# Delta stage of a gated DeltaNet layer: 16x16 diagonal blocks inverted on GpSimd, three doubling levels in place of seven, the next item's front ahead

### What does this kernel compute?

```python
    lmat = jnp.einsum('bhnid,bhnjd->bhnij', kb, k) * decay * strict
    amat = lmat + jnp.eye(C, dtype=jnp.float32)
    u = lax.linalg.triangular_solve(amat, vb, left_side=True, lower=True, unit_diagonal=True)
    w = lax.linalg.triangular_solve(amat, kb * jnp.exp(gc)[..., None], left_side=True, lower=True, unit_diagonal=True)
    qk = jnp.einsum('bhnid,bhnjd->bhnij', q, k) * decay

    def step(S, xs):
        qn, kn, un, wn, gn, qkn = xs
        v_new = un - jnp.einsum('bhck,bhkv->bhcv', wn, S)
        o = (jnp.einsum('bhck,bhkv->bhcv', qn * jnp.exp(gn)[..., None], S)
             + jnp.einsum('bhij,bhjv->bhiv', qkn, v_new))
        ...
```

### What was edited?

The block size of the inverse starts at 16. `lower` of an item goes to memory, its 32 diagonal blocks of 16x16 come back with one block on each of 32 partitions (four loads), GpSimd solves them row by row in 31 operations that depend on one another, the result goes through memory again, and one VectorE operation spreads it over the block diagonal. Three levels (16, 32, 64) follow. The front of an item (transposes and gram of k, norms, `lower`, k_beta, k_end) stands within the item before, and its k projection two items ahead; buffers that live across items are doubled. Loops are unrolled, scalars and taps are read in place, and constants are made in the conditioning stage. Fill counts change.

```diff
-FILLS = (6, 4, 6, 3, 3, 8, 5, 5)
-LEVELS = 7
+BASE = 16
+NB = P // BASE
+FIRST_LEVEL = 4
+LEVELS = 3
+ROW = BASE * QW + BASE
+FILL_Q, FILL_K, FILL_MID, FILL_NEXT, FILL_W, FILL_V, FILL_S = 6, 12, 5, 4, 6, 5, 4
...
+            def fetch_base(i):
+                sp.wait_ge(lower_done, i + 1)
+                after(low_loaded, 16 * QT * i)
+                sp.dma_start(low_rows[0:P * QW].rearrange("(p w) -> p w", p=P), lower[i % 2][:]).then_inc(low_stored, 16)
+                sp.wait_ge(low_stored, 16 * (i + 1))
+                after(base_made, i)
+                blocks = low_rows.rearrange("(n m) -> n m", n=NB)[:, 0:BASE * QW].rearrange("n (c t r) -> n c t r", c=BASE, t=QT)
+                for t in range(QT):
+                    sp.dma_start(base_l[t * NB:(t + 1) * NB], blocks[:, :, t, 0:BASE]).then_inc(low_loaded, 16)
+
+            def spread_base(i):
+                sp.wait_ge(base_made, i + 1)
+                after(base_loaded, 16 * i)
+                sp.dma_start(base_rows.rearrange("(q m) -> q m", q=QT * NB), base_t[:].rearrange("q r c -> q (r c)")).then_inc(base_stored, 16)
+                sp.wait_ge(base_stored, 16 * (i + 1))
+                after(inv_made, i)
+                sp.dma_start(base_b[:], base_rows.rearrange("(t n r c) -> (n r) t c", t=QT, n=NB, r=BASE)).then_inc(base_loaded, 16)
...
+            for i in range(ITEMS):
+                if i + 2 < H:
+                    load_pieces(i + 2, 2, SPLIT_PIECES)
+                elif i + 2 < ITEMS:
+                    load_splits(i + 2)
...
+                if i + 1 < ITEMS:
+                    fetch_base(i + 1)
+                if i + 2 < ITEMS:
+                    load_cum(i + 2)
+                if i >= 1:
+                    store(i - 1)
+                if i + 1 < ITEMS:
+                    spread_base(i + 1)
...
+            def invert_base(i):
+                pool.wait_ge(low_loaded, 16 * QT * (i + 1))
+                after(base_stored, 16 * i)
+                n = steps * i
+                nc.gpsimd.tensor_scalar(base_t[:], base_l[:].rearrange("q c r -> q r c"), -1.0, 1.0, ALU.mult, ALU.mult).then_inc(base_step, 1)
+                for j in range(1, BASE - 1):
+                    rows, cols = BASE - 1 - j, j
+                    new = base_u[:, 0:rows * cols].rearrange("q (r c) -> q r c", c=cols)
+                    n += 1
+                    pool.wait_ge(base_step, n)
+                    nc.gpsimd.tensor_tensor(new, base_l[:, j, j + 1:].unsqueeze(2).to_broadcast([QT * NB, rows, cols]),
+                                            base_t[:, j:j + 1, 0:cols].to_broadcast([QT * NB, rows, cols]), ALU.mult).then_inc(base_step, 1)
+                    n += 1
+                    pool.wait_ge(base_step, n)
+                    nc.gpsimd.tensor_tensor(base_t[:, j + 1:, 0:cols], base_t[:, j + 1:, 0:cols], new, ALU.subtract).then_inc(base_step, 1)
...
+                nc.gpsimd.affine_select(out=base_t[:], in_=base_t[:], compare_op=ALU.is_ge, fill=0.0, base=-1,
+                nc.gpsimd.affine_select(out=base_t[:], in_=base_t[:], compare_op=ALU.not_equal, fill=1.0, base=0,
...
+            def item(i):
...
+                if i + 2 < H:
+                    split_low(i + 2, 0)
+                    split_low(i + 2, 1)
+                roots(i)
+                if i + 2 < H:
+                    split_low(i + 2, 2)
+                    split_low(i + 2, 3)
+                if i + 1 < ITEMS:
+                    invert_base(i + 1)
...
+            def spread_inverse(i):
+                dve.wait_ge(base_loaded, 16 * (i + 1))
+                for h in range(2):
+                    after(level_tr[h], at(i - 1, LEVELS - 1))
+                nc.vector.tensor_tensor(inv[:].rearrange("p (t n c) -> p t n c", t=QT, n=NB),
+                                        base_b[:].unsqueeze(2).to_broadcast([P, QT, NB, BASE]),
+                                        base_mask[:].rearrange("p (n c) -> p n c", n=NB).unsqueeze(1).to_broadcast([P, QT, NB, BASE]),
+                                        ALU.mult).then_inc(inv_made, 1)
...
+            def item(i):
+                V = i + 1
+                more, ahead = i + 1 < ITEMS, i + 2 < ITEMS
+                spread_inverse(i)
+                if more:
+                    silu(i + 1, K_SLOT)
+                    exponents(i + 1)
+                dve.wait_ge(kq_gram, V)
...
                 masked_gram(attn, b4, attn_done)
+                if i > 0:
                     normalise_output(i - 1)
+                if more:
+                    scale_keys(i + 1)
+                for l in range(LEVELS):
+                    merge(i, l, 0)
+                    merge(i, l, 1)
...
                 if more:
+                    silu(i + 1, Q_SLOT)
...
+                if ahead:
+                    for j in range(TAPS):
+                        convolve(i + 2, K_SLOT, j)
...
+            def front(i):
+                pe.wait_ge(silu_done[K_SLOT], i + 1)
...
+                transposes(b0, act_k).then_inc(k_tr, 1)
...
+                each(b2, act_k, act_k).then_inc(kk_gram, 1)
+
+            def item(i):
+                V = i + 1
+                order = [(i + 1, Q_SLOT), (i + 1, V_SLOT), (i + 2, K_SLOT), (i + 1, Z_SLOT)]
...
                 pe.wait_ge(silu_done[Q_SLOT], V)
...
                 transposes(b5, act_q).then_inc(q_tr, 1)
...
                 each(b4, act_k, act_q).then_inc(kq_gram, 1)
-                fill(FILLS[1])
-                pe.wait_ge(lower_done, V)
-                pe.wait_ge(sq_q_done, V)
-                for h in range(2):
-                    for t in (2 * h, 2 * h + 1):
-                        last = nc.tensor.transpose(one(bank_0[h], t), one(lower, t), ident[:])
-                    last.then_inc(level_p[h], 1)
-                fill(FILLS[2])
-                for s in range(1, LEVELS):
+                fill(FILL_Q)
+                if i + 1 < ITEMS:
+                    front(i + 1)
+                fill(FILL_K)
+                for l in range(LEVELS):
                     for h in range(2):
...
+                        if l == 0:
+                            pe.wait_ge(inv_made, V)
...
+                        pair(bank_p[h], lower[i % 2], inv, h).then_inc(level_p[h], 1)
```

More of the change, by code:

```diff
@@ L513, in deltanet_phase @@
         attn = sb("attn", [P, QW])
-        lower = sb("lower", [P, QW])
+        lower = [sb(f"lower{i}", [P, QW]) for i in range(2)]
         inv = sb("inv", [P, QW])
@@ new lines, in deltanet_phase, with at, seen @@
+        scan_v, scan_vs, scan_s, scan_st = (sems(" ".join(f"{n}{t}" for t in range(QT))) for n in "scan_v scan_vs scan_s scan_st".split())
+        w_cols = w_in.rearrange("(k p) n -> p k n", p=P)
+        block = ctx.enter_context(nc.Block())
+        bank_p, bank_q, bank_t = (b0, b3), (b1, b4), (b2, b5)
+        ACC = (0, 1, 0)
+        TANH = (0, 1, 1, 0)
+        def at(i, l):
+            return LEVELS * i + l + 1
+        def seen(c, i):
+            return i if c in (Q_SLOT, K_SLOT) else i + 1
@@ L553, in deltanet_phase @@
[L553 to L574, removed]
@@ L588, in deltanet_phase @@
[L588 to L605, removed]
@@ L608, in at_levels @@
[L608 to L629, removed]
@@ new lines, in evacuate @@
+                a = ACC[c]
+                h = halo[:, i % H, c, :]
+                if c == V_SLOT:
+                    after(tap[3][V_SLOT], i)
+                elif c == K_SLOT:
+                    after(tap[3][Q_SLOT], i)
+                    after(halo_saved[Q_SLOT], i)
+                else:
+                    after(tap[3][K_SLOT], i + 1)
+                    after(halo_saved[K_SLOT], i + 1)
+                after(halo_saved[c], i)
+                nc.scalar.activation(conv_in[:, a, 0:TAPS - 1], h, ACT.Copy).then_inc(halo_read[c], 1)
@@ new lines, in tanh_half, with take_transpose @@
+                s, n = before[c] if (c, i) != (K_SLOT, 1) else (K_SLOT, 1)
+                after(silu_done[s], n)
+                if c == Z_SLOT:
+                    act.wait_ge(projected[Z_SLOT], seen(Z_SLOT, i))
+                    src = pa[1][:]
+                else:
+                    act.wait_ge(tap[3][c], i + 1)
+                    src = conv_acc[:, ACC[c], :]
+                nc.scalar.activation(tanh[:, TANH[c], :], src, ACT.Tanh, scale=0.5).then_inc(tanh_done[c], 1)
+            def take_transpose(i, l):
@@ L987, in item, with after, convolve @@
                 nc.scalar.activation(sq_q[:], b3[:], ACT.Square).then_inc(o_sq, 1)
[L988 to L992 removed]
+                if i + 2 < ITEMS:
+                    evacuate(i + 2, K_SLOT)
+                for n in hm_pieces(i):
+                    split_hm_high(n)
+                if i + 2 < ITEMS:
+                    tanh_half(i + 2, K_SLOT)
             evacuate(0, K_SLOT)
+            tanh_half(0, K_SLOT)
             evacuate(0, Q_SLOT)
[L996 removed]
+            front(0)
+            grow_row(0)
             tanh_half(0, Q_SLOT)
             evacuate(0, V_SLOT)
[L999 to L1000 removed]
```

(155 more changed lines are left out.)

887 lines of the change are left out of this document (393 added, 494 removed).

### Where does the old version spend its time?

One profiled execution on the slowest core, in us unless ns is written; L12 is line 12 of the kernel. 1 busy time (PEld: TensorE's weight loads), 2 busy tenths in 40 slices (PEclk: granted clock), 3 DMA queues, 4 the chain that ended last, 5 costly groups with the idle time before them and its releaser, 6 DMA issues. The chain is left out here.

```text
span 3034.5 us, 50093 instructions
## 1 busy us (share of the span) xinstructions
PE 2642.2 (87%) x15478; PEld 2250.4 (74%) x15479; DVE 1936.7 (64%) x3379; ACT 1131.9 (37%) x2064; POOL 953.4 (31%) x874
## 2 busy tenths in 40 slices
PE   6699999999999999999998799359999999999900
PEld 3588888888888888888886588348888888888700
DVE  1577776766767667676675677655548665466357
ACT  3334343332323323233332211044447664466222
POOL 0633331110111101111110355343337553455356
PEclk9799999999999999999999899669999999999955
DMA  8443443322323223132233544176669887788675
GB/s 334 133 160 109 163 166 133 122 110 83 122 95 122 103 91 122 68 122 89 104 149 151 179 155 139 70 262 259 243 245 390 334 330 256 268 315 313 244 255 209
DMA packets 210418, 555.10 MB, mean 183 GB/s; under 512 B 19628, under 2 KB 69044, under 8 KB 200884
## 3 DMA queue, kind: packets, MB, share of 16 engines
q1 hardware_dynamic: 186596, 468.70, 42.2%
q0 software_dynamic: 11808, 43.00, 4.1%
q10 hardware_dynamic: 11824, 41.03, 3.3%
HBM read 444.23 MB, written 108.45 MB: 182 GB/s over the span
## 5 line engine op out<-in xcount | busy, mean ns | idle before, releaser
L1252 PE MATMUL handed_pa<-handed_hm,handed_w_hi 128*128 (+1 forms) x2016 | 761.5, 422 | 19.1 <-ACT delta_conv_in L902 8.8
L1252 PEld LDWEIGHTS handed_pa<-handed_hm,handed_w_hi 128*128 128x128 f32 x2016 | 371.5, 190 | 70.7 <-issue 10.8
L1252 PE MATMUL handed_pa<-handed_hm,handed_w_lo 128*128 (+1 forms) x1008 | 405.2, 402 | 0.0
L2102 POOL TENSOR_TENSOR expert_down_lo<-expert_raw,expert_down_hi 128x1024 fp32r<-128x1024 f32 x128 | 329.4, 2605 | 203.3 <-ACT expert_down_hi L2138 203.3
L2195 DVE TENSOR_TENSOR expert_up_lo<-expert_raw,expert_up_hi 128x1024 fp32r<-128x1024 f32 x256 | 323.8, 1334 | 13.4 <-ACT expert_up_hi L2138 12.5
L929 ACT ACTIVATE delta_inv_t<-delta_b 128x256 f32<-128x256 f32 x384 | 147.6, 384 | 489.4 <-PE delta_b L1341 432.6
L2138 ACT CAST expert_up_hi<-expert_raw 128x1024 fp32r<-128x1024 f32 x256 | 246.8, 1063 | 52.7 <-DMA expert_raw<-in_w_up 52.7
L1298 PE MATMUL delta_b<-delta_inv,delta_lower 128*128 128x128 f32 x1536 | 238.3, 278 | 16.8 <-DVE delta_v_beta L1087 16.1
L1298 PEld LDWEIGHTS delta_b<-delta_inv,delta_lower 128*128 128x128 f32 x1536 | 214.3, 192 | 45.0 <-DVE delta_inv L1052 28.0
L839 POOL TENSOR_TENSOR delta_o_s<-delta_o_s,delta_o_sum 128x4 f32<-128x4 f32 x32 | 16.1, 502 | 711.2 <-DVE delta_o_sum L1205 711.2
L1015 DVE SCALAR_TENSOR_TENSOR delta_conv_acc<-delta_conv_in,delta_conv_w_item,delta_conv_acc 128x512 f32<-128x512 f32 x288 | 226.4, 786 | 2.5
(11 more groups left out here) (345 smaller groups left out, 5739.9 us busy)
## 6 DMA issues: line engine op xcount, KB each, us to landing
expert_raw<-in_w_gate SPq DMA_DIRECT2D x128, 512.0 KB, 7.3
expert_raw<-in_w_up SPq DMA_DIRECT2D x128, 512.0 KB, 8.7
expert_raw<-in_w_down SPq DMA_DIRECT2D x64, 1024.0 KB, 8.9
handed_w_hi<-w_split SPq DMA_DIRECT2D x24, 2048.0 KB, 9.2
handed_w_lo<-w_split SPq DMA_DIRECT2D x24, 2048.0 KB, 13.6
y_rows<-expert_y_out ACTq DMA_DIRECT2D x50, 512.0 KB, 6.6
handed_w_raw<-in_w_in SPq DMA_DIRECT2D x128, 128.0 KB, 2.6
w_split<-handed_w_hi SPq DMA_DIRECT2D x8, 2048.0 KB, 6.8
```

Source lines behind the costliest of these rows:

```text
L1252: last = nc.tensor.matmul(pa[c % 2][:], w[par][:, k, c, :], x, start=(k == 0 and part == 0), stop=(k == KT - 1 and part == 2))
L2102: nc.gpsimd.tensor_tensor(lo, raw[i][:, j, :], hi.bitcast(F32), ALU.subtract).then_inc(lo_made[i], 1)
```

### What were the times without the change?

| what | value |
|---|---|
| time, median of 3 | 3038.09 us (3034.98 to 3038.41) |
| the profiled execution, its time and its span | 3036.14 us, 3034.5 us |
| busy, share of the span: PE, PEld, DVE, ACT, POOL | 87%, 74%, 64%, 37%, 31% |
| 900 to 1200 us, in the delta stage: PE, PEld, DVE, ACT, POOL busy | 286.83, 254.62, 206.56, 101.53, 41.13 us |
| 1800 to 1900 us, after the delta stage: PE, DVE busy | 100.00, 78.04 us |
| 2000 to 3034 us: PE, DVE, ACT, POOL busy | 864.11, 600.95, 529.87, 502.78 us |
| small operations of GpSimd (128x4), busy each, 300 to 1500 us | 193 to 512 ns; power 1099 ns |

### What happened to the run time?

Change in run time: -4.8%.

| | before | after |
|---|---|---|
| time, median of 4 runs | 3038.25 us (3034.98 to 3042.41) | 2890.72 us (2887.95 to 2898.21) |
| ratio, 95% interval | | 0.9518 (0.9496 to 0.9539) |
| span of the profiled run | 3034.5 us | 2889.8 us |
| busy over the span: PE, DVE, ACT, POOL | 87%, 64%, 37%, 31% | 84%, 62%, 36%, 44% |

The account below looks back on a forecast made before the run. TensorE's list bounds the delta stage, the memory chain beside or just above it: 43 us for most items, 46 for six, 5.8 x 25 + 2.8 x 6 = 162 us less, plus a few us of masks; 2870 us, range 2785 to 2985.

Parts of the forecast that it names:

- The size of what leaves TensorE: Delta stage: transposes of `lower` and three of six following doubling levels leave TensorE, some 7.1 us per item.
- That a shorter list shortens the stage by as much: Delta stage: TensorE sets the pace, so its shorter list takes an item from 48.8 to 41.7 us.
- The item's length before: Delta stage before the change: two items stand 48.8 us apart (904.92 to 953.71).
- The chain through memory beside TensorE's list: Delta stage, once per item: 35 to 42 us, beside or just above TensorE's 41.7; 43 us for most items.
- The early items: First six items: GpSimd also makes the weights' low parts, the chain is longer; 46 us each, 2.8 us less.
- The start: Ahead of the items: only a few us of mask making moved to the front.
- my 162 us: Whole delta stage: 5.8 x 25 + 2.8 x 6 = 162 us less, before a few us of mask making.

Follow-up runs that it names:

- the long inversion: The changed kernel with each of the 14 products of the GpSimd inversion computed five times, 56 more operations per item; 3335.89 us.

### Why was the prediction right?

The main cause of the gain is that TensorE's list became 64 records shorter per item (four transposes and three doubling levels), in an order of work that lets it use the room. TensorE set the pace before, busy 286.83 of 300 us, and sets it after, 279.81 of 300 us. With each record of the three remaining levels issued twice, 60 more per item, the steady period rose from 41.2 to 47.8 us, and the kernel took 3082.18 us, more than the 3038.25 us of before: the new order without the shorter list gains nothing. The shorter list without the new order gains little: 60 records fewer in the old order took the period from 47.4 to 45.5 us, both together take it to 41.2 us.

Point by point:

- **The size of what leaves TensorE: right.** I put 7.1 us per item on the removed records. Putting 60 back cost 6.6 us, 0.11 us each, which makes 7.1 us for 64. The steady period fell by 6.2 us (47.4 to 41.2 us over 25 periods).
- **That a shorter list shortens the stage by as much: right only with the new order.** I wrote that whatever shortens TensorE's list shortens the stage as long as nothing else takes over, and gave the order of the work no price. In the old order 1.9 of some 6.6 us came out. That the new order is needed was not in the sum.
- **The item's length before: wrong, harmless.** I took 48.8 us from one pair of neighbours. The mean of the 25 periods is 47.4 us, most of them near 46.7; I had hit one of a few longer ones. That I still came out at 41.7 us for TensorE's list is partly luck.
- **The chain through memory beside TensorE's list: too long in my sum.** This is the way from one spread inverse through `lower` of the next item, memory, GpSimd's inversion and memory again. I wrote 35 to 42 us and so reckoned 43 us per item. The terms that I gave do not add up to that: 10, 2 to 5, 2.5, 13 and 4.5 us are 32 to 35 us. One turn measured 31.0 us: 6.8 to the end of `lower` (I had 10, an estimate from no row), 4.0 for the store, 2.7 for the loads, 12.9 for the inversion, 4.6 for the way back. So the addition failed, and with it the tie that I drew from it. The chain has 8 to 10 us of slack: leaving out 24 of the 28 row operations changed no steady period, and 21 us more of them lengthened it by 12.6. The period came out 1.8 us under my 43; as I had also taken the item of before 1.4 us too long, the gain per item was 6.2 us against my 5.8.
- **The early items: wrong in size, and in cause for the larger part.** I had 46 us, because GpSimd makes the weights' low parts there and the chain would be the longer path. They took 51.3 us, more than the 49.7 us of before. Shortening the inversion by 9 us took off only 1.1 us, so there is another path of about that length; lengthening it by 21 us lengthened them by 20.6, so the chain has no slack there either. ScalarE splits two pieces of weights ahead of the next item's front, and waits for these raw weights to land; TensorE waited 5.6 us per item for `k_end`, which ScalarE makes only after them. With the front put ahead of the splits (and the fetch of the lower matrix ahead of the weight loads) the early periods took 46.7 us and the kernel 2867.38 us.
- **The start: left out.** I had a few us for masks. In the first item nothing stands beside the chain, and TensorE waited 31.6 us; the first item ended 19.5 us later than before, although the load of the stage's input was issued 4.7 us earlier (107.75 against 112.49 us). So no price of the masks shows ahead of the stage, and the first item itself costs some 24 us more. Issuing that item's 256 KB store ahead of 8 MB of weight stores gave 9 us back.
- **The last item: left out.** Its front is done within the item before; the last period is 29.2 instead of 41.0 us.

The number is nearer than its parts. 25 periods gave 155 us against my 145, the last item and the end 17 us against none, and the early items and the start took 27 us where I had them give 17: an error of 44 us one way and of 27 us the other, which partly cancel by luck. Together that is 145 us less against 162. Also, my 162 us off 3038 us, with a few us added for the masks, is near 2880 us, and not the 2870 us that I named; measured were 2890.72 us.

What the records alone would have brought was seen in a run with four of seven levels in the old order, without the GpSimd inversion and with the inverse left unfinished: 2972.07 us, 45.5 us per item, 1.9 us of gain. TensorE then waited about 2.1 us per item for the silu of v and 1.7 us for that of z, waits that the kernel of before does not have. So the shorter list needed other work put beside it. Which part of the new order does that, the moved front, the convolution steps of v between earlier levels or the unrolled loops, was not separated.

### What carries over to other kernels?

Where one engine is busy over 90% of a stage, count the records that leave its list at the distance between their starts (here 0.11 us), not at their duration (0.28 us), and take the item's length from many marks, not from two. A chain that is laid over one item needs a slack of its own: add its terms one by one and hold the sum against the item. The places to look for its price are those where nothing stands beside it: the first item, and the items in which an engine has extra work ahead of it in its list. Removing steps of a stage also removes the cover under which other engines' work was hidden: check what was placed between those steps.

### What did the runs show of the hardware?

**A small store behind large ones.** On one issuing queue a 256 KB store needed 21 us when 8 MB of stores had been issued just ahead of it, and 2.4 us when it was issued ahead of them. The Trainium skill, *DMA: Bandwidth & Descriptors*, section "Queues, rings and completion order", says that each DMA engine consumes the descriptors of a ring in order; the 21 us and the 10.6 us of the inverse's 32 KB store behind the same 8 MB agree with it.

**VectorE's steps are longer beside GpSimd's.** In the steady stretch before the change every one of 192 convolution steps of VectorE (two tensor inputs) took 740 to 754 ns. After it, the steps take up to 1819 ns; the timeline shows the long ones at the end of an item, beside GpSimd's 128x512 subtraction:

```profile
L1018 DVE SCALAR_TENSOR_TENSOR delta_conv_acc<-delta_conv_in,handed_conv_all,delta_conv_acc x217: 740/747/1819, 490.3 to 1478.6; 128x512 f32<-128x512 f32 x109
```

```profile
957.49 3.39 DVE L1018 SCALAR_TENSOR_TENSOR delta_conv_acc<-delta_conv_in,handed_conv_all,delta_conv_acc 128x512 f32<-128x512 f32 x3
...
959.04 1.29 POOL L805 TENSOR_TENSOR handed_hm<-handed_hm 128x512 fp32r<-128x512 f32 x1
...
1164.80 2.33 DVE L1018 SCALAR_TENSOR_TENSOR delta_conv_acc<-delta_conv_in,handed_conv_all,delta_conv_acc 128x512 f32<-128x512 f32 x3
```

GpSimd's row operations stretch likewise, from a median of 0.26 us to 0.6 to 0.8 us for single ones. The Trainium skill, *GPSIMD Engine Reference*, section "Specifications", names a shared SBUF interface and contention with VectorE instructions that have two SBUF inputs; the trace fits, but no run took one of the two away. The stage itself does so at its end: the subtraction runs last at 1124.88 us, and from then on the three steps take 2.33 us (the row at 1164.80) instead of 3.39. It bears on the path: the last convolution of k leads to TensorE's front. From the 23rd period on that subtraction and ScalarE's copy for it have no more work, and the period is 40.5 instead of 41.5 us. The kernel of before has the same subtraction, but beside other operations of VectorE (at 907.57 us beside `delta_expo`).

**The granted clock was lower where TensorE had gaps.** With the long inversion it was 0.87 in a stretch where TensorE was busy 222.46 of 300 us, against 1.00 at 279.81 us. In 200 to 450 us, the early items, it was 1.00 before the change (TensorE busy 231.15 of 250 us), 0.93 after it (199.99 us) and 0.97 with the front put ahead of the splits (215.20 us). In the first item of after, where TensorE waited, it stood at the lower of its two levels (0.50 in 140 to 145 us, 1.2 instead of 2.4 GHz).
